# Norm scales and offsets: 128-fold DMA broadcasts, or single rows spread by TensorE

**Profile.** How to read it: one execution, slowest core, us unless ns; L and a number is a source line. 1 busy time by engine, 2 the same in 40 slices (tenths; PEclk the granted TensorE clock), 3 DMA queues, 4 the chain that set the end, 5 groups by cost and what they waited for, 6 DMA issues and landing times.

```text
span 894.1 us, 13327 instructions; the slowest of 8 cores (880.2 to 894.1 us)
## 1 busy us (share of the span) xinstructions
PE 780.3 (87%) x4420; PEld 396.5 (44%) x4420; DVE 503.0 (56%) x794; ACT 335.6 (38%) x575; POOL 256.0 (29%) x333
## 2 busy tenths in 40 slices
PE   0579668887989987989999989999999999999992
PEld 0234233543435443434444434656666644444441
DVE  5687849787995565674445546512222226656655
ACT  1448456466635624643552452311121211121121
POOL 3512621255321343312114301211100004344343
PEclk9999669798989998999999999999999999999996
DMA  7999451442538744716236753599965152232311
GB/s 193 194 169 175 129 179 36 142 95 94 143 88 189 165 75 114 174 40 149 65 80 132 157 127 95 165 183 179 192 116 93 25 188 95 98 118 74 118 48 70
DMA packets 50434, 110.89 MB, mean 124 GB/s; under 512 B 7488, under 2 KB 25664, under 8 KB 49856
## 3 DMA queue, kind: packets, MB, share of 16 engines
q0 software_dynamic: 11456, 39.59, 27.6%
q1 hardware_dynamic: 33584, 65.61, 23.2%
q10 hardware_dynamic: 5328, 4.85, 1.6%
HBM read 117.07 MB, written 32.61 MB: 167 GB/s over the span
## 4 chain that ended last, share of the span: by engine, by line
PE 54%; DVE 18%; issue 11%; ACT 8%; DMA 6%; POOL 2%; DVEq 1%; ACTq 0%; SPq 0%; POOLq 0%
PE ps L960 30%; PE ps L1148 9%; PE ps L824 4%; PE ps L790 4%; PE ps L777 3%; DVE s_U L1666 2%; DVE s_bst L1572 2%; ACT s_dres L1545 2%; DVE s_X L1616 1%; DVE s_dres L2037 1%; DVE s_dres L2023 1%; DMA s_wgu<-wgu 1%; DMA s_b<-ln_in_b 1%; PE ps L944 1%; DVE s_X L1619 1%
## 5 line engine op out<-in xcount | busy, mean ns | idle before, releaser
L960 PE MATMUL ps<-s_hT,s_wgu 128*128 128x512 bf16 (+3 forms) x1760 | 318.9, 341 | 8.4 <-DMA s_wgu<-wgu 2.4
L960 PEld LDWEIGHTS ps<-s_hT,s_wgu 128*128 128x128 bf16 x1760 | 171.9, 98 | 147.1 <-issue 19.5
L1148 PE MATMUL ps<-s_wd,s_gT 128*128 128x512 bf16 x704 | 152.3, 379 | 1.0 <-DVE s_gT L1812 1.0
L1395 ACT ACTIVATE s_stmp<-ps 128x512 f32<-128x512 f32 (+3 forms) x110 | 56.7, 515 | 166.0 <-PE ps L960 157.3
L777 PE MATMUL ps<-s_hT,s_win 128*128 128x512 bf16 (+1 forms) x448 | 101.7, 383 | 17.7 <-ACT s_hT L1377 6.2
L1812 DVE TENSOR_TENSOR s_gT<-s_stmp,ps 128x346 bf16<-128x346 f32 (+3 forms) x73 | 38.8, 532 | 129.6 <-PE ps L960 129.6
L1148 PEld LDWEIGHTS ps<-s_wd,s_gT 128*128 128x128 bf16 x704 | 68.7, 98 | 84.2 <-issue 1.6
L630 POOL DMA_DIRECT2D s_wgu<-wgu x50 | 28.6, 572 | 185.8 <-PE ps L960 140.1
L1545 ACT ACTIVATE s_dres<-s_dres,s_rs 128x512 f32<-128x512 f32 (+1 forms) x34 | 25.9, 809 | 140.8 <-POOL s_rs L755 140.8
L777 PEld LDWEIGHTS ps<-s_hT,s_win 128*128 128x128 bf16 x448 | 41.2, 104 | 71.1 <-issue 37.7
L1812 DVE TENSOR_TENSOR s_gst<-s_stmp,ps 128x512 bf16<-128x512 f32 x37 | 25.4, 686 | 80.2 <-ACT s_stmp L1395 44.9
(11 more groups left out here) (177 smaller groups left out, 983.8 us busy)
## 6 DMA issues: line engine op xcount, KB each, us to landing
s_wgu<-wgu POOLq DMA_DIRECT2D x50, 512.0 KB, 7.0
h_d<-s_Rr SPq DMA_DIRECT2D x17, 512.0 KB, 4.6
s_dres<-h_d SPq DMA_DIRECT2D x16, 512.0 KB, 3.5
y_p<-s_dres SPq DMA_DIRECT2D x32, 256.0 KB, 2.1
h_d<-s_X SPq DMA_DIRECT2D x15, 512.0 KB, 5.3
s_Rr<-h_d SPq DMA_DIRECT2D x15, 512.0 KB, 4.4
s_X<-xp SPq DMA_DIRECT2D x14, 512.0 KB, 4.3
s_wd<-wd POOLq DMA_DIRECT2D x11, 512.0 KB, 15.0
```

What stands on the lines that cost most here:

```text
L960: m = e.matmul(ps[:, b, 0:N], lhsT=wgu[:, x, g, k, :], rhs=hT[:, k, c0:c0 + N], start=(k == 0), stop=(k == 7))
L1148: t = e.matmul(ps[0:P, b, :], lhsT=gT[:, f, c0:c0 + P], rhs=wd[:, f, 512 * half:512 * half + 512], start=(f == 0), stop=(f == NF - 1))
L1395: e.activation(out=stmp[:, 0:N], in_=ps[:, M.bank("gu", f, t, 0), 0:N], func=AF.Silu).then_inc(*up("act_done", "ev", "gu", f, t, 0))
```

**Starting point.**

| | before |
|---|---|
| median of 3 runs | 899.26 us (890.33 to 926.78) |
| profiled execution | 895.66 us, its slowest core's span 894.1 us |
| PE, DVE, ACT, POOL busy | 780.3, 503.0, 335.6, 256.0 us |
| chain that ended last | PE 54%, DVE 18%, issue 11%, ACT 8%, DMA 6% |
| DMA moved by the core | 110.89 MB |
| mean granted TensorE clock | 0.948 of full on that core |

**Task.**

```python
hp = _layer_norm(concat([meta, x_prompt]), ln_in_g, ln_in_b)   # input LayerNorm
hs = _layer_norm(x_sample, ln_in_g, ln_in_b)
# in the layer, for hp and hs alike
proj = h @ w_in          # RG-LRU and gated linear attention branches
mix  = concat(lru_out, gla_out) @ w_out
h = _layer_norm(ALPHA * h + mix, ln1_g, ln1_b)
h = _layer_norm(ALPHA * h + swiglu(h), ln2_g, ln2_b)

def _layer_norm(x, g, b):
    mu, var = mean(x), mean((x - mu) ** 2)
    return (x - mu) * rsqrt(var + 1e-5) * g + b
```

**Modification.** The four rows of the input norm and of the second norm come as `lnrow`, two DMAs of four 512-wide pieces, which land on partitions 0, 32, 64 and 96. They are the first that SyncE issues. TensorE multiplies each piece with a row of ones (fp32), which puts it on 128 partitions of a PSUM bank; eight matmuls fill the eight banks. ScalarE moves the banks to g0, b0, g1 and b1 before its first cast, and TensorE waits for the last move before its first transposition. The rows and the ones lie in U, which is not used yet. The broadcasts of g0, b0, g1 and b1 are gone; those of g2 and b2 stay.

```diff
-        load_x(0)
-        load_x(1)
-        for k, t in enumerate((g0, b0)):
-            e.dma_start(out=t[:, :], in_=(lng, lnb)[k][0].partition_broadcast(128)).then_inc(*land("ld_g0", "gb0", k))
-        for t in (2, 3, 4):
+        for i in range(2):
+            e.dma_start(out=rows[i][0:128:32, :], in_=lnrow[i]).then_inc(*land("ld_g0", "lnrow", i))
+        for t in range(5):
             load_x(t)
...
         load_x(t_of(1, 2))
-        for k, t in enumerate((g1, b1)):
-            e.dma_start(out=t[:, :], in_=(lng, lnb)[k][1].partition_broadcast(128)).then_inc(*land("ld_g1", "gb1", k))
...
+    rows = [U[:, i, 0:512] for i in range(2)]
+    ones = U[:, 2, 0:128]
+    GB = (g0, g0, b0, b0, g1, g1, b1, b1)
...  TensorE
+        w.wait_ge(*at("ones"))
+        w.wait_ge(*at("lnrow", 1))
+        for i in range(8):
+            r = slice(32 * (i % 4), 32 * (i % 4) + 1)
+            t = e.matmul(ps[:, i, :], lhsT=ones[r, :], rhs=rows[i // 4][r, :], start=True, stop=True)
+            if i % 4 == 3:
+                t.then_inc(*up("mm_done", "mm", "gb", i // 4))
         w.wait_ge(*at("identb"))
+        w.wait_ge(*at("gbev", 7))
         for t in range(5):
             T(0, t)
...  ScalarE
+        for i in range(8):
+            w.wait_ge(*at("mm", "gb", i // 4))
+            h = 512 * (i % 2)
+            e.activation(out=GB[i][:, h:h + 512], in_=ps[:, i, :], func=AF.Copy).then_inc(*up("act_done", "gbev", i))
...
         for t in range(5):
             cast(0, t)
...  VectorE
+        e.memset(ones, 1.0).then_inc(*up("dve_done", "ones"))
...  in fin(L, t)
-            w.wait_ge(*at("gb%d" % L, 1))
+            w.wait_ge(*at("gb", L, 0))
             e.scalar_tensor_tensor(out=s[:P, :], in0=s[:P, :], scalar=mv[:P, x, 0:1], in1=g[:P, :], op0=ALU.subtract,
                                    op1=ALU.mult).then_inc(*up("dve_done", "xg", L, t))
             w.wait_ge(*at("xg", L, t))
+            w.wait_ge(*at("gb", L, 1))
             e.scalar_tensor_tensor(out=s[:P, :], in0=s[:P, :], scalar=rs[:P, x, 0:1], in1=b[:P, :], op0=ALU.mult,
                                    op1=ALU.add).then_inc(*up("dve_done", "h", L, t))
```

More of the change, by code:

```diff
@@ L30 @@
 ALLB = (0, 1, 2, 3, 4, 5, 6, 7)
-SEMS = ("ld_pv ld_id ld_tri ld_gw ld_w0 ld_w1 ld_w2 ld_w3 ld_w4 ld_w5 ld_w6 ld_w7 ld_wo ld_g0 ld_g1 ld_g2 "
+SEMS = ("ld_pv ld_id ld_tri ld_gw ld_w0 ld_w1 ld_w2 ld_w3 ld_w4 ld_w5 ld_w6 ld_w7 ld_wo ld_g0 ld_g2 "
         "ld_x0 ld_x1 ld_x2 ld_x3 ld_x4 ld_r0 ld_r1 ld_r2 sp_h0 sp_h1 sp_h2 sp_h3 sp_h4 sp_r0 sp_r1 sp_r2 "
@@ L100, in build_once @@
     scT_in = din("scT", [128, 4, 3, NS])
-    lng = [din("ln_in_g", [D]), din("ln1_g", [D]), din("ln2_g", [D])]
-    lnb = [din("ln_in_b", [D]), din("ln1_b", [D]), din("ln2_b", [D])]
+    lnrow = din("lnrow", [2, 4, 512])
+    g2_in = din("ln2_g", [D])
+    b2_in = din("ln2_b", [D])
     w_in = din("w_in", [128, W_END])
@@ L553, in sync_prog @@
         for k, t in enumerate((g2, b2)):
-            e.dma_start(out=t[:, :], in_=(lng, lnb)[k][2].partition_broadcast(128)).then_inc(*land("ld_g2", "gb2", k))
+            e.dma_start(out=t[:, :], in_=(g2_in, b2_in)[k].partition_broadcast(128)).then_inc(*land("ld_g2", "gb2", k))
         for ix in range(3, 6):
@@ L1041, in pe_prog @@
                 w.wait_ge(*at("osqS0"))
-                w.wait_ge(*at("ones"))
+                w.wait_ge(*at("ones2"))
                 b = room("rmsS")
@@ L1172, in evT @@
                 *up("act_done", "ev", "T", L, t))
+        for i in range(8):
+            w.wait_ge(*at("mm", "gb", i // 4))
+            h = 512 * (i % 2)
+            e.activation(out=GB[i][:, h:h + 512], in_=ps[:, i, :], func=AF.Copy).then_inc(*up("act_done", "gbev", i))
+        M.same(("gb", 0, 0), ("gbev", 1))
+        M.same(("gb", 0, 1), ("gbev", 3))
+        M.same(("gb", 1, 0), ("gbev", 5))
+        M.same(("gb", 1, 1), ("gbev", 7))
         for t in range(5):
@@ L1839, in dve_prog @@
                 w.wait_ge(*at("ssq", 7))
-                e.memset(osq[:, 128:256], 1.0).then_inc(*up("dve_done", "ones"))
+                e.memset(osq[:, 128:256], 1.0).then_inc(*up("dve_done", "ones2"))
                 w.wait_ge(*at("ev", "sgs"))
@@ L2093 @@
     shared = {
-        "ln_in_g": f(ln_in_g), "ln_in_b": f(ln_in_b),
-        "ln1_g": f(ln1_g)[0], "ln1_b": f(ln1_b)[0], "ln2_g": f(ln2_g)[0], "ln2_b": f(ln2_b)[0],
+        "lnrow": f(np.stack([f(ln_in_g), f(ln_in_b), f(ln1_g)[0], f(ln1_b)[0]], 0).reshape(2, 4, 512)),
+        "ln2_g": f(ln2_g)[0], "ln2_b": f(ln2_b)[0],
         "w_in": f(np.concatenate(parts, 1)), "gaw": f(lru_gate_a_w)[0], "gxw": f(lru_gate_x_w)[0], "alw": f(gla_alpha_w)[0],
```

**Outcome.** The edit hardly moved the run time (-0.39%).

| | before | after |
|---|---|---|
| median of 20 runs each | 895.54 us | 892.41 us |
| ratio of after to before, 95% interval | | 0.9961 (0.9944 to 0.9977) |
| profiled execution | 895.66 us, its slowest core's span 894.1 us | 892.45 us, its slowest core's span 890.9 us |
| mean granted TensorE clock | 0.948 of full on that core | 0.951 of full on that core |

The kernel became 0.39% faster, some 3.5 us of 895.5 (0.0039 x 895.5), with an interval of 2.1 to 5.0 us. (Three of the 20 runs before and two of the 20 after took over 925 us; the ratio leaves them out.)

A forecast was written before the change was run, and what follows sets the result against it. The prediction took the kernel's start to be bound by the path that makes the first normalised tiles. It summed 3.5 us there and 3 us from the later broadcasts to 6.5 us off 895, about 889 us, range 877 to 900.

The forecast's parts named there:

- The start: First normalised tiles on VectorE: g0 and b0 ready earlier would move the first projection forward, taken as 3.5 us.
- The 12.97 us: Start of the first normalisation before, after VectorE waited 5.41 us for b0; the new start was counted from it.
- the path to g0 alone: Kernel start: rows there at about 3.6 us, four matmuls to 8.1, two moves giving g0 at 9.3.
- the x tiles lose 1 MB of traffic ahead of them: Kernel start: the x tile loads would have 1 MB less DMA traffic ahead; no separate gain given.
- The later broadcasts: g1 and b1: without their 1 MB, ScalarE's 6.0 us wait for the queued sample state shrinks; half counted, 3 us.
- After that TensorE carries both gains to the end: Rest of the kernel: the 3.5 and 3 us would both reach the end, 6.5 us in all.
- The rival of 903 us: Weight loads from 20 us on: an earlier start meets them, traffic and clock shift unfavourably, nothing kept; no separate chance given.

The follow-up runs named there:

- that half alone: The kernel before with g1 and b1 not loaded but set to one and zero by GpSimd; ratio to before 0.9988 (0.997 to 1.0007).
- the other half alone: The changed kernel with g1 and b1 by 128-fold DMA broadcasts again, g0 and b0 still by TensorE; ratio to before 0.9983 (0.9961 to 1.0005).

**Why the prediction was right in its direction and its range, and too high in its gain.**

The prediction was 889 us (877 to 900) by two gains, 3.5 us at the start and 3 us from the later broadcasts, added up and carried to the end by TensorE. Measured were 892.4 us and 3.5 us of gain (ratio 0.9961, 0.9944 to 0.9977).

- **The main cause of the gain is the earlier arrival of g0 and b0.** The first normalisation began at 9.9 us instead of 11.9 on the mean of the cores, and at 10.33 instead of 12.97 on the slowest cores of the two profiles. With the row loads behind two x tiles it began at 11.7, and nothing of the gain was measured (1.0004, 0.9983 to 1.0026), although all the rest of the change was in place. With the two broadcasts of the kernel before issued three tiles later it began at 16.2, and the kernel took 1.0064 times as long (1.0039 to 1.009). Two limits remain. With g0 and b0 early and the later broadcasts back in place, the gain alone is not clear of noise (0.9983, 0.9961 to 1.0005), so how much of the 0.39% the start makes is open. And the first operation of a normalisation no longer waits for b0, which could be worth up to 1.3 us at the start by an estimate from its length (1.27 us); no run tried this alone, but the kernel with the row loads behind two x tiles had it too and gained nothing.
- **The start was over-sized: 3.5 us forecast, 2.0 measured.** Two steps failed. The 12.97 us is one of the late cores; the eight of them began between 10.04 and 13.02. And the forecast put the new start at 9.3 by the path to g0 alone. That path was done even sooner, at 8.6, since four fp32 matmuls of one row took 2.1 us and not 4.5, though a table load of 1.28 us came in. But the x tiles now stand behind the row loads: the second tile landed at 7.5 to 8.7 us instead of 5.1 to 6.2, and its statistics (1.3 us), once hidden in the wait for b0, lie ahead of the first normalisation. A path that gets short shows the next one. That the x tiles lose 1 MB of traffic ahead of them held for the third to the fifth, not for the first two. The Trainium skill ("ScalarE activation tables: per-element evaluation and per-set limits", section "What a function is on this engine") puts a table load at 1283 ns; the trace agrees, 1.28.
- **The later broadcasts: the mechanism was there, the term was not additive.** The 3 us were half of a wait of 6.0 us for the sample state, and that was the longest of eight cores: the others had 0.6 to 3.0, the mean was 2.3. Without these broadcasts it was gone on all cores, and the weights came sooner. With that half alone the mean core was 3.2 us ahead at 293 us, with the other half alone 4.3, with both 3.7: both shorten the same waits, as either alone brings the fifth weight load from 51.0 to 57.7 us nearer (48.4 to 56.9 and 47.7 to 52.4). Neither half alone is clear of noise at the end (0.9988, 0.997 to 1.0007; 0.9983, 0.9961 to 1.0005).
- **"After that TensorE carries both gains to the end" failed.** The mean core was 3.7 us ahead at 292 us and kept 1.0 to 1.8; the rest of the 3.5 us of the slowest core comes from cores that end closer together (10.8 us from fastest to slowest instead of 13.5 or 14.3). Behind 292 us TensorE lost the lead to three things: its wait for a weight load grew from 1.4 to 2.1 us, as the load took 9.1 us instead of 8.4; on five cores instead of one the granted clock then fell to its lower level, and 16 matmuls took 5.30 us instead of 3.61; and its wait for a residual tile grew from 2.4 to 4.4 us. Why the loads take longer is not shown. The weight load took 9.46 us where the neighbouring core issued its own within 2 us, and 8.31 otherwise, and the change brought neighbours from 2.4 to 12.5 us apart to 1.1 to 2.8. The Trainium skill, "HBM Reference", section "Specifications (TRN2)", says that the two cores of a pair share one HBM domain's bandwidth; the sorting by distance fits this, as it finds next to nothing for cores two or four away (8.57 to 8.56 us, 8.60 to 8.52). With VectorE of every second core held up for 4.3 us near 130 us, the load took 8.3 us and the stretch behind it was as short as before; but the undelayed cores ended at 884.0 us, no sooner than the earlier core of each pair does without a delay (882.8). With the same delay on both cores of every second pair the undelayed ones ended at 887.9.
- **The sum: 6.5 us forecast, 3.5 measured**, and the range of 877 to 900 held since it was wide enough for no gain at all (895.5).
- The rival of 903 us, an earlier start that meets the weight loads and a worse clock, did not come about, but loads that come late and a clock that falls did take a part of the gain, at 282 us and later and not at 20.

Still open: whether the loss is the neighbour's doing at all, and how much of it. The distances come from one profiled execution of each kernel and are counted from each core's own start; that execution lost 3.8 us in 50 where the mean of many lost 1.9 to 2.7 in all (3.7 less 1.8 or 1.0), and no core ended sooner for being pulled away from its neighbour. That the clock fell because TensorE waited is read from the order of the rows and from which cores it fell on (2.1 to 2.9 us of waiting against 0.7 to 1.95), not tested.

**What to carry to other kernels.**

Before taking a time from the slowest core's profile, look how far the other cores stand from it: a wait that only some cores have is worth less than it shows, and two changes that end the same wait are not to be added. When a new small load replaces a large one, its place in the queue decides: here the same rows behind two tiles gave nothing. When a change makes the cores run more in step, look at the loads that TensorE waits for: here such a load took 1.15 us longer beside a neighbour's. And when some cores of a run are set apart by a delay, compare them with the cores that are in front without it, not with the mean of all.

**What the runs showed of the hardware.**

- A 512 KB weight load beside two others took 9.46 us where the neighbouring core issued the same within 2 us, and 8.31 otherwise; cores two or four away made no difference (8.57 to 8.56, 8.60 to 8.52). This is a sorting of 64 loads, not a test.
- Neighbouring cores did not end close together: in 264 pairs of the kernels before and after the smallest difference of their spans was 3.3 us, while of as many pairs four cores apart 57 were within 2 us. Neighbours that issued a load 1.1 us apart near 282 us ended 5.0 us apart.
- Eight fp32 matmuls of one row by 512 columns, on four row groups, took 3.79 us, against 1.13 us for one with 128 rows.
- In the two kernels the granted clock fell at the start of the burst of 16 matmuls behind a weight load on the six cores where TensorE had just waited 2.1 to 2.9 us, and on none of the ten where it had waited 0.7 to 1.95 us. The burst took 5.30 us on the six and 3.6 to 4.1 on the ten.
- An 8 KB row load was used 2.1 us after its issue when it stood first in the queue (issued at 1.06, used at 3.18); with a second one behind it, both were used 3.0 us after the issue of the first (1.06, 4.03), and behind two tiles of 640 KB it was 5.2 us (1.98, 7.19).
